# Moving the gate multiplication of w_ff2 from DVE to GpSimd in a one-core decoder layer

## The chip, the cores and the metric

The kernel runs on one core of one Trainium2 chip. The metric is the device time of one execution in microseconds; the value quoted for a kernel is the median of its runs. The engines are named as in the profile: PE is TensorE (PEld its weight loads), DVE is VectorE, ACT is ScalarE, POOL is GpSimd, SP is SyncE, and SPq is the part of SP that issues DMAs.

## What is computed

One decoder layer over 2048 tokens of 1024 channels in float32. Only its last line matters here, the squared-ReLU MLP whose result is scaled by the gate g2 and added to x:

```
mod = (c_act @ w_ada[l] + b_ada[l])[:, None, :]
sh1, sc1, g1, sh2, sc2, g2 = jnp.split(mod, N_MOD, axis=-1)
...
h = rms_norm(x, norm2_g[l]) * (1.0 + sc2) + sh2
x = x + g2 * (jnp.square(jax.nn.relu(h @ w_ff1[l])) @ w_ff2[l])
```

The gate g2 depends on the column alone, so the kernel multiplies the columns of w_ff2 (4096 x 1024) by it once and uses the scaled matrix in place of w_ff2.

## The kernel before

All work is written out by hand for each engine, with semaphores between them; each engine takes its instructions in the order in which they stand. Every float32 product is made of three products of a rounded "high" part and a "low" remainder: ACT makes the high part by a copy, DVE the low part by a subtraction.

The MLP runs twice, for the token halves hc = 0 and hc = 1 (1024 tokens each). The first matrix product takes the 4096 hidden columns in FG = 16 groups of 256. Groups 0 and 1 are plain. Groups g = 2 to 15 (`fast(g)`) use a scheme of seven products in place of eight, numbered 0 to 6, each of 12 matmuls of 128x512. In this text "product 4 of a group" is the fifth of the seven. Then eight chunks of the second matrix product follow (`chunk`, lines 2952 to 2954), which read the scaled w_ff2 from DRAM in pieces of 2 MB (`load_right`, line 893).

In one fast group DVE does, in this order:
- the square of the previous group's second ReLU (L2247) and the last of its sums (`u_sum4`, L2276), which SP stores;
- four sums of the next group's weights (`w1_sums`, L2280), once those are loaded (`load_w1`, L867, 1 MB);
- three remainders (`w1_tail`, L2296), a square (L2247) once ACT has made the ReLU of this group (L1679), two more remainders;
- `fold(0, g)` (L2393): one tile of w_ff2 is multiplied by the gate;
- L2425, which adds the bank that product 4 has finished to a kept part. Its semaphore `sum22` is what PE waits for ahead of product 6;
- a square (L2251), two remainders, L2435 (after product 5), a square, three sums (L2265, L2266, L2268);
- `fold(1, g)` (L2393): a second tile.

The folds exist in hc = 0 alone, 13 times (k = g - 2 = 0 to 12). The first tile is 128x1536 (once 128x1024), the second always 128x1024. In both halves the rest of the group is the same.

Everything goes through one DMA queue, issued by SP in its own written order. In a fast group it is: wait for the last product of the previous group (`fast_done`), `load_w1` of the next group, three sums of the previous group (L870), `store_fold(1, k-1)` (L902), a store of a square, the fourth sum, `load_fold(0, k)` (L898), a store of a square, `load_fold(1, k)`, a store of a square, `store_fold(0, k)`. `store_fold` waits on `folded`, `load_fold` on the store that empties its tile. At the start of group 15 SP waits until the stores of the first tiles are complete (L973), then issues `load_right(0)`, and behind it the first loads for the second matrix product.

In a fast group ACT copies the first weight slice of the next group (L1600, waits for `load_w1`) ahead of L1671, the copy of a bank that product 4 needs (`reseeded`).

GpSimd's list ends, before the change, with `att_sq_last` (L1203), long before the MLP. SBUF tile w_gated0 holds the first tile, w_gated1 the second; there is one buffer of each.

Of the kernel before, what the change touches and what calls it, by code (L numbers as in the profile page):

```python
# [19 lines left out]
ALU = mybir.AluOpType  # L20
# [3 lines left out]
P = 128  # L24
# [6 lines left out]
BLK = 512  # L31
# [18 lines left out]
def shared_taps(b):  # L50
# [12 lines left out]
PLAIN = 2  # L63
# [13 lines left out]
FOLDS = FAST - 1  # L77
FOLDED = ([(3 * i, min(3, 20 - 3 * i), 0) for i in range(7)] + [(3 * i, 3, 1) for i in range(6)],
          [(20 + 2 * i, 2, 0) for i in range(6)] + [(18 + 2 * i, 2, 1) for i in range(7)])
# [125 lines left out]
def trunk(nc, x, c, w_ada, b_ada, norm1_g, norm2_g, w_in, w_out, q_norm_g, k_norm_g, lam_params,  # L205
# [3 lines left out]
    with ctx:  # L209
# [3 lines left out]
        def sb(name, kb, shape, dt=F32):  # L213

            return nc.alloc_sbuf_tensor_at("sb_" + name, shape, dt, offset=base + int(kb * KB))

        def sem(name):
            return ctx.enter_context(nc.semaphore(name))
# [31 lines left out]
        gate_row = sb("gate_row", 6, [P, 2, D])  # L250
# [121 lines left out]
        stage_st, ln_st, mod2_ready = [[sem(f"{n}{s}") for s in range(2)] for n in ("stage_st", "ln_st")] + [sem("mod2_ready")]  # L372
# [23 lines left out]
        upper_done, folded = sem("upper_done"), sem("folded")  # L396
        fold_ld, fold_st = x_ld, qk_ld
# [49 lines left out]
        def att_scaling(j):  # L447

            return (att_tiles(j).rearrange("p i (a d) -> p (i a) d", d=VD),
                    ams[:, 32:48].rearrange("p (a o) -> p a o", o=1).to_broadcast([P, 16, VD]),  # L450
                    gain_sub[:, :].rearrange("p (o d) -> p o d", o=1).to_broadcast([P, 16, VD]))
# [114 lines left out]
        def x_rows(hc, t):  # L566
            return x_late(t) if hc else x_new[:, t, :]
# [48 lines left out]
        def fold_no(k):  # L616

            return 16 * (NT // 2 + k)
# [5 lines left out]
        def fold_tile(b, k):  # L624
            return w_gated[b][:, 0:FOLDED[b][k][1], :]
# [19 lines left out]
        def group_no(hc, g):  # L645
            return hc * FG + g
# [407 lines left out]
        def _(pool):  # L1054
# [128 lines left out]
            for u in range(STEPS):  # L1183
# [14 lines left out]
                if j is not None:  # L1198
# [4 lines left out]
            pool.tensor_tensor(out=att_sq_last[:, :, :], in0=att_tiles(LAST), in1=att_tiles(LAST),  # L1203
                               op=ALU.mult).then_inc(asq_ready, 1)


        @block.scalar
        def _(act):
# [534 lines left out]
        def _(dve):  # L1743
            V = nc.vector
# [264 lines left out]
            for h in range(2):  # L2009
                w0 = h * NI  # L2010
                for t in range(HT):
                    n = h * HT + t
# [26 lines left out]
                for cc, b in blocks:  # L2039
# [5 lines left out]
                                    in1=gated[:, cc, blk], op=ALU.mult).then_inc(conf_ready, 1)  # L2045
# [162 lines left out]
            y, root, gain = att_scaling(LAST)  # L2208
# [4 lines left out]
            for hc in range(2):  # L2213
                n0 = hc * HT

                for t in range(HT):
                    n = n0 + t
# [3 lines left out]
                    for cb in range(2):  # L2221
                        o, col = 2 * n + cb, slice(cb * BLK, (cb + 1) * BLK)
                        y = x_rows(hc, t)[:, col]
                        dve.wait_ge(wo_mm, o + 1)
                        V.tensor_tensor(out=wo_gated[hc][:, :], in0=psum[:, 4 + o % 4, :], in1=gate_row[:, 0, col],
                                        op=ALU.mult).then_inc(wo_read, 1)
# [6 lines left out]
                        if t == HT - 1 and cb == 0:  # L2233
                            dve.wait_ge(w1p_hi, PLAIN * hc + 1)
                            V.tensor_tensor(out=w_lo[2][:, :], in0=w1_first[hc][:, :], in1=f32(w_hi[2][:, :]),  # L2235
                                            op=ALU.subtract).then_inc(w1p_lo, 1)
# [8 lines left out]
                def square(j, b):  # L2245
                    y = u_full[j][b][:, :]
                    V.tensor_tensor(out=y, in0=y, in1=y, op=ALU.mult).then_inc(sq_ready, 1)  # L2247
# [6 lines left out]
                def fast_no(g):  # L2254
                    return FAST * hc - PLAIN + g

                def u_sums(g):

                    Gg = group_no(hc, g)
                    (a11, a21), (a12, a22) = [[u_full[j][b][:, :] for b in range(2)] for j in range(2)]  # L2260
                    s1, s2, s3, s4 = [u_sum[:, i, :] for i in range(4)]
                    dve.wait_ge(sq_ready, 4 * Gg + (4 if g < PLAIN else 3))
                    if Gg:
                        dve.wait_ge(sum_st, 48 * Gg)
                    V.tensor_tensor(out=s1, in0=a21, in1=a22, op=ALU.add).then_inc(sum_ready, 1)  # L2265
                    V.tensor_tensor(out=s3, in0=a11, in1=a21, op=ALU.subtract).then_inc(sum_ready, 1)  # L2266
                    dve.wait_ge(sum_ready, 4 * Gg + 1)
                    V.tensor_tensor(out=s2, in0=s1, in1=a11, op=ALU.subtract).then_inc(sum_ready, 1)  # L2268

                def u_sum4(g):  # L2270
                    Gg = group_no(hc, g)
                    dve.wait_ge(sq_ready, 4 * Gg + 4)
                    dve.wait_ge(sum_ready, 4 * Gg + 3)
                    if Gg:
                        dve.wait_ge(sum4_st, 16 * Gg)
                    V.tensor_tensor(out=u_sum[:, 3, :], in0=u_full[1][0][:, :], in1=u_sum[:, 1, :],  # L2276
                                    op=ALU.subtract).then_inc(sum_ready, 1)
# [15 lines left out]
                def w1_tail(g, i):  # L2293
                    hi, low, full = weights(g, i)
                    dve.wait_ge(w1_hi_ready, SLOTS * fast_no(g) + i + 1)
                    V.tensor_tensor(out=low, in0=full, in1=f32(hi), op=ALU.subtract).then_inc(w1_lo_ready, 1)  # L2296
# [21 lines left out]
                def last_comb_tail():  # L2318
                    dve.wait_ge(t_hi, 4 * hc + 4)
                    for hi, low, full in last_combined():  # L2320
                        ins = V.tensor_tensor(out=low, in0=full, in1=f32(hi), op=ALU.subtract)
                    ins.then_inc(t_lo, 1)
# [19 lines left out]
                def right_add(c, i):  # L2342

                    G = chunk_no(hc, c)
                    (r11, r12), (r21, r22) = [[right_part(j, a) for a in range(2)] for j in range(2)]
                    dve.wait_ge(right_ld, 16 * (G + 1))
                    if G:
                        dve.wait_ge(slot_lo, 2 * SLOTS * G)
                    dve.wait_ge(right_summed, 4 * G + i)
                    a, b = ((r12, r11), (r22, right_sum[0][:, :, :]), (r22, r12), (r21, right_sum[1][:, :, :]))[i]  # L2350
                    V.tensor_tensor(out=right_sum[i][:, :, :], in0=a, in1=b, op=ALU.subtract).then_inc(right_summed, 1)
# [33 lines left out]
                        ins = V.tensor_copy(y, two(side_of(s), p))  # L2385
                    ins.then_inc(part_read, 1)

                def fold(b, g):
                    k = g - PLAIN
                    if hc == 0 and k < FOLDS:  # L2390
                        y, (_, n, a) = fold_tile(b, k), FOLDED[b][k]
                        dve.wait_ge(fold_ld[b], fold_no(k + 1))
                        V.tensor_tensor(out=y, in0=y, in1=gate_row[:, 1:2, a * BLK:(a + 1) * BLK].to_broadcast([P, n, BLK]),  # L2393
                                        op=ALU.mult).then_inc(folded, 1)

                def fast(g):
                    n, last = fast_no(g), g == FG - 1
                    if g == PLAIN:
                        last_comb_tail()
                        u_sums(PLAIN - 1)  # L2400
                        u_sum4(PLAIN - 1)
                    else:
                        dve.wait_ge(fast_relu, 2 * n)
                        square(1, 0)
                        u_sum4(g - 1)
                    if last:
                        right_add(0, 0)
                        right_add(0, 1)
                    else:
                        w1_sums(g + 1)  # L2410
                        for i in range(3):
                            w1_tail(g + 1, i)
                    dve.wait_ge(fast_relu, 2 * n + 1)
                    square(0, 0)
                    if last:
                        right_add(0, 2)
                        right_add(0, 3)
                    else:
                        for i in range(3, 5):
                            w1_tail(g + 1, i)  # L2420
                    fold(0, g)
                    dve.wait_ge(fast_mm, SLOTS * n + 5)
                    dve.wait_ge(copied, n + 1)
                    dve.wait_ge(u11_st, 16 * group_no(hc, g))
                    V.tensor_tensor(out=u_full[1][1][:, :], in0=psum[:, 1, :], in1=u_part[:, :],  # L2425
                                    op=ALU.add).then_inc(sum22, 1)
                    dve.wait_ge(sum22, n + 1)
                    square_of_positive(1, 1)
                    if last:
                        tails(0, 0)  # L2430
                    else:
                        for i in range(5, SLOTS):
                            w1_tail(g + 1, i)
                    dve.wait_ge(fast_mm, SLOTS * n + 6)
                    V.tensor_tensor(out=u_full[0][1][:, :], in0=psum[:, 3, :], in1=u_part[:, :],  # L2435
                                    op=ALU.add).then_inc(sum12, 1)
                    dve.wait_ge(sum12, n + 1)
                    square_of_positive(0, 1)
                    if last:
                        tails(0, 1)  # L2440
                    u_sums(g)
                    fold(1, g)

                difference_of_halves(hc, HT - 1)
                h_tail(NT + n0 + HT - 1, h_tmp2[hc])
# [560 lines left out]
```

## Time and profile before

| what | value |
|---|---|
| median of 3 runs | 2306.15 us (2303.45 to 2309.29) |
| the profiled execution | 2303.62 us |
| its span, first to last instruction | 2301.7 us |
| PE busy | 2207.7 us, 96% of the span |
| DVE busy | 1846.1 us, 80% |
| ACT busy | 1121.8 us, 49% |
| POOL busy | 358.6 us, 16% |
| mean granted TensorE clock | 0.989 |

The page divides the span into 40 slices of 57.5 us; each digit is the busy share in tenths:

```profile
PE   7999999987999999999999999998999999999998
DVE  6548796989989886788888998877687777898887
POOL 0343043833455640000000000000000000000000
DMA  7441435130000035268888543447234444743434
```

The fast groups of hc = 0 lie at about 983 to 1259 us (slices 18 to 22), those of hc = 1 at about 1715 to 1988 us. POOL has nothing after slice 15. A row of a group of instructions gives busy time, the mean of one, and the idle time ahead of them with what ended it. A row of the waits gives the total, how often and the longest.

### The profile page before, as it was taken

To read this page: it belongs to the slowest core of one execution; us is meant where nothing else is said; L and a number is where in the kernel's file an instruction comes from. 1 tells how busy PE (TensorE), PEld (TensorE's weight loads), DVE (VectorE), ACT (ScalarE), POOL (GpSimd) and SP (SyncE) were. 2 spreads that over 40 slices of the span, in tenths; PEclk is the share of its full clock that TensorE was granted. 3 is DMA by queue.
4 is the path that set the end of the run, shared out by engine and by line. 5 is a ranking of instruction groups with operands and counts; after the bars stand their busy time and mean duration, and the time that the engine had idled before them with its cause. 6 is when DMAs were issued, how large, how long until landed. Compare 5 with 4: busy or idle time off the path is not lost. (4 is left out here: it accounts for less than half of the span.)

```text
span 2301.7 us, 29815 instructions
## 1 busy us (share of the span) xinstructions
PE 2207.7 (96%) x11258; PEld 1853.9 (81%) x11258; DVE 1846.1 (80%) x2593; ACT 1121.8 (49%) x1787; POOL 358.6 (16%) x285
## 2 busy tenths in 40 slices
PE   7999999987999999999999999998999999999998
PEld 4988897866889888878888788887887888878887
DVE  6548796989989886788888998877687777898887
ACT  4532554448888864433334545443343333545452
POOL 0343043833455640000000000000000000000000
PEclk9999999989999999999999999999999999999999
DMA  7441435130000035268888543447234444743434
GB/s 270 160 160 47 147 119 165 37 106 28 15 15 24 10 125 178 88 224 290 280 282 305 184 169 133 173 152 250 101 119 143 154 154 155 255 161 137 169 137 174
DMA packets 185738, 345.10 MB, mean 150 GB/s; under 512 B 11496, under 2 KB 83452, under 8 KB 184572
## 3 DMA queue, kind: packets, MB, share of 16 engines
q1 hardware_dynamic: 185508, 343.16, 43.9%
q8 instruction: 90, 1.47, 0.3%
q14 instruction: 52, 0.43, 0.1%
q10 hardware_dynamic: 88, 0.04, 0.0%
HBM read 236.20 MB, written 106.95 MB: 149 GB/s over the span
## 5 line engine op out<-in xcount | busy, mean ns | idle before, releaser
L2952 PE MATMUL ps<-sb_h_hi 128*128 128x512 f32 x512 | 200.1, 391 | 7.9 <-ACT ps L1710 2.6
L2954 PE MATMUL ps<-sb_h_hi,sb_h_lo 128*128 128x512 f32 x512 | 199.3, 389 | 0.0
L2953 PE MATMUL ps<-sb_h_lo,sb_h_hi 128*128 128x512 f32 x512 | 199.2, 389 | 0.0
L2918 PE MATMUL ps<-sb_h_hi,sb_w_hi 128*128 128x512 f32 x448 | 176.8, 395 | 9.1 <-DVE sb_u_full L2425 9.0
L2601 PE MATMUL ps<-sb_h_hi,sb_w_hi 128*128 128x512 f32 x448 | 177.4, 396 | 0.7 <-DVE sb_w_lo L2235 0.7
L2919 PE MATMUL ps<-sb_h_lo,sb_w_hi 128*128 128x512 f32 x448 | 175.4, 392 | 0.0
L2603 PE MATMUL ps<-sb_h_hi,sb_w_lo 128*128 128x512 f32 x448 | 174.5, 389 | 0.0
L2602 PE MATMUL ps<-sb_h_lo,sb_w_hi 128*128 128x512 f32 x448 | 174.4, 389 | 0.0
L2116 DVE TENSOR_SCALAR_CACHE_REDUCE sb_scores<-ps 128x1024 f32<-128x1024 f32 (+7 forms) x160 | 139.6, 891 | 12.4 <-PE ps L2815 6.9
L2952 PE MATMUL ps<-sb_w_hi 128*128 128x512 f32 x384 | 149.4, 389 | 0.0
L2953 PE MATMUL ps<-sb_w_lo,sb_w_hi 128*128 128x512 f32 x384 | 149.4, 389 | 0.0
L2954 PE MATMUL ps<-sb_w_hi,sb_w_lo 128*128 128x512 f32 x384 | 149.4, 389 | 0.0
L1894 DVE SCALAR_TENSOR_TENSOR ps<-sb_conf,sb_col,ps 128x512 f32<-128x512 f32 x208 | 140.4, 747 | 0.0
L2792 PE MATMUL ps<-sb_v_sb,sb_a_t 128*128 128x64 f32 x1088 | 139.1, 268 | 0.0
L2812 PE MATMUL ps<-sb_k_stack,sb_q_stack 128*128 128x512 f32 (+3 forms) x320 | 112.9, 418 | 23.1 <-DVE sb_scores L2116 18.3
L2792 PEld LDWEIGHTS ps<-sb_v_sb,sb_a_t 128*128 128x128 f32 x1088 | 134.6, 192 | 0.5 <-ACT sb_q_stack L1474 0.2
L2920 PE MATMUL ps<-sb_h_hi,sb_w_lo 128*128 128x512 f32 x336 | 131.9, 393 | 0.0
L2918 PE MATMUL ps<-sb_w_hi,sb_w_hi 128*128 128x512 f32 x336 | 130.7, 389 | 0.0
L2919 PE MATMUL ps<-sb_w_lo,sb_w_hi 128*128 128x512 f32 x336 | 130.7, 389 | 0.0
L2383 DVE TENSOR_TENSOR sb_out<-sb_out,ps 128x1024 f32<-128x1024 f32 x100 | 120.5, 1215 | 8.0 <-PE ps L2954 8.0
L1649 ACT ACTIVATE sb_h_hi<-sb_h_lo_full 128x1024 fp32r<-128x1024 f32 x64 | 67.8, 1059 | 117.8 <-DMA sb_h_lo_full<-left_scratch 117.8
L2952 PEld LDWEIGHTS ps<-sb_h_hi 128*128 128x128 f32 x512 | 96.1, 188 | 31.3 <-issue 8.6
(342 smaller groups left out, 5924.3 us busy)
## 6 DMA issues: line engine op xcount, KB each, us to landing
left_scratch<-sb_u_sum SPq DMA_DIRECT2D x128, 256.0 KB, 5.9
sb_right<-w_gated_scratch SPq DMA_DIRECT2D x16, 2048.0 KB, 8.7
sb_h_lo_full<-left_scratch SPq DMA_DIRECT2D x64, 512.0 KB, 3.8
sb_w_full<-in_w_ff SPq DMA_DIRECT2D x28, 1024.0 KB, 6.3
left_scratch<-sb_u_full SPq DMA_DIRECT2D x96, 256.0 KB, 2.3
sb_w_full<-left_scratch SPq DMA_DIRECT2D x48, 512.0 KB, 3.3
sb_w_raw<-in_w_in SPq DMA_DIRECT2D x16, 1024.0 KB, 6.0
sb_ada<-in_w_ada SPq DMA_DIRECT2D x32, 512.0 KB, 5.3
```

What stands on the lines that cost most here:

```text
L1894: ins = V.scalar_tensor_tensor(out=dst, in0=src, scalar=w, in1=dst, op0=ALU.mult, op1=ALU.add)
L2116: V.tensor_scalar(prob(u, m, c0, n), sc_pair(r)[:, 0:n], -SCALE, None, ALU.mult, ALU.min, accum_out=part_min[:, s, m, c0 // WIDE:c0 // WID ...
L2601: M(dst, ah, bh, start=(n == 0), stop=False)
L2602: M(dst, ah, bl, start=False, stop=False)
L2603: ins = M(dst, al, bh, start=False, stop=(n == last))
L2792: ins = M(psum[:, 6 + i % 2, hd * VD:(hd + 1) * VD], a_t[gn % 3][:, k * P:(k + 1) * P], v_sb[:, k0 + k, hd * VD:(hd + 1) * VD], start=(k0 ...
L2918: M(psum[:, bank, :], wh[:, k, :], rh[:, k, :], start=fresh and k == 0, stop=False, skip_group_check=True)
L2919: M(psum[:, bank, :], wh[:, k, :], rl[:, k, :], start=False, stop=False, skip_group_check=True)
L2920: ins = M(psum[:, bank, :], wl[:, k, :], rh[:, k, :], start=False, stop=k == DC // 2 - 1, skip_group_check=True)
L2952: M(dst, hi[:, k, tok], hi[:, 2 + k, :], start=fresh and k == 0, stop=False, skip_group_check=True)
L2953: M(dst, hi[:, k, tok], low[:, 2 + k, :], start=False, stop=False, skip_group_check=True)
L2954: ins = M(dst, low[:, k, tok], hi[:, 2 + k, :], start=False, stop=k == 1, skip_group_check=True)
```

## The change

`fold` and its two calls leave DVE's list. GpSimd gets, at the end of its own list, a loop over the 13 steps and the two tiles: it waits for the tile's load (`fold_ld`), multiplies the tile by the gate with the same operands in the same order, and increments `folded` as DVE did. SP's list, the tiles and the loads are unchanged.

```
@@ gpsimd, after att_sq_last
+            pool.wait_ge(mod2_ready, 2)
+            for k in range(FOLDS):
+                for b in range(2):
+                    y, (_, n, a) = fold_tile(b, k), FOLDED[b][k]
+                    pool.wait_ge(fold_ld[b], fold_no(k + 1))
+                    pool.tensor_tensor(out=y, in0=y, in1=gate_row[:, 1:2, a * BLK:(a + 1) * BLK].to_broadcast([P, n, BLK]),
+                                       op=ALU.mult).then_inc(folded, 1)
@@ vector
-                def fold(b, g):
-                    k = g - PLAIN
-                    if hc == 0 and k < FOLDS:
-                        y, (_, n, a) = fold_tile(b, k), FOLDED[b][k]
-                        dve.wait_ge(fold_ld[b], fold_no(k + 1))
-                        V.tensor_tensor(out=y, in0=y, in1=gate_row[:, 1:2, a * BLK:(a + 1) * BLK].to_broadcast([P, n, BLK]),
-                                        op=ALU.mult).then_inc(folded, 1)
-
...
-                    fold(0, g)
...
-                    fold(1, g)
```

## Rows read from the trace of the kernel before

**Rows 1.** Windows: length, busy time by engine, PE clock, DMA share, GB/s.
```profile
1005.00:1010.00 5.00, 5.00 (x20) 4.02 (x19) 4.93 (x8) 0.60 (x1) 0.00 (x0) 0.82 0.68 231
...
1035.00:1055.00 20.00, 20.00 (x89) 16.42 (x88) 16.49 (x25) 6.94 (x13) 0.00 (x0) 1.00 0.88 297
```
**Rows 2.** Waits, 980 to 1300 us (fast groups of hc 0): total, times, longest.
```profile
DVE sb_sum_full L2280 <- DMA sb_w_full<-in_w_ff: 23.6, 12, 3.1
...
PE ps L2918 <- DVE sb_u_full L2425: 6.3, 3, 4.9
```
**Rows 3.** Waits, 1700 to 2040 us (fast groups of hc 1).
```profile
DVE sb_sum_full L2280 <- DMA sb_w_full<-in_w_ff: 51.4, 12, 4.4
...
PE ps L2918 <- DVE sb_u_full L2425: 2.7, 1, 2.7
```
**Rows 4.** Line 1688, each group's last ReLU, in either half: durations, first and last start.
```profile
L1688 ACT ACTIVATE sb_u_full<-ps x14: 598/599/602, 1008.3 to 1259.3; 128x512 f32<-128x512 f32 x14
...
L1688 ACT ACTIVATE sb_u_full<-ps x14: 598/600/600, 1740.3 to 1988.1; 128x512 f32<-128x512 f32 x14
```
**Rows 5.** Timeline, first fast groups: start, length, engine, instruction, idle before it.
```profile
1001.51 1.76 DVE L2393 TENSOR_TENSOR sb_w_gated<-sb_w_gated,sb_gate_row 128x1536 f32<-128x1536 f32 x1 [0.36 <-DMA sb_w_gated<-in_w_ff]
1003.18 0.68 DVE L2425 TENSOR_TENSOR sb_u_full<-ps,sb_u_part 128x512 f32<-128x512 f32 x1
...
1008.30 0.60 ACT L1688 ACTIVATE sb_u_full<-ps 128x512 f32<-128x512 f32 x1 [8.74 <-PE ps L2920]
...
1028.38 0.60 ACT L1688 ACTIVATE sb_u_full<-ps 128x512 f32<-128x512 f32 x1 [6.50 <-PE ps L2920]
```
**Rows 6.** Timeline of one later fast group, all engines.
```profile
1091.76 0.69 DVE L2280 TENSOR_TENSOR sb_sum_full<-sb_w_full 128x512 f32<-128x512 f32 x1 [1.55 <-DMA sb_w_full<-in_w_ff]
...
1093.96 0.58 ACT L1671 ACTIVATE ps<-ps 128x512 f32<-128x512 f32 x1 [1.57 <-PE ps L2920]
...
1098.97 0.39 PE L2920 MATMUL ps<-sb_w_hi,sb_w_lo 128*128 128x512 f32 x1
...
1099.23 1.76 DVE L2393 TENSOR_TENSOR sb_w_gated<-sb_w_gated,sb_gate_row 128x1536 f32<-128x1536 f32 x1
...
1100.91 0.68 DVE L2425 TENSOR_TENSOR sb_u_full<-ps,sb_u_part 128x512 f32<-128x512 f32 x1
...
1104.83 0.38 SPq L867 DMA_DIRECT2D sb_w_full<-in_w_ff  x1
...
1106.09 0.69 DVE L2268 TENSOR_TENSOR sb_u_sum<-sb_u_sum,sb_u_full 128x512 f32<-128x512 f32 x1
```
**Rows 7.** Two lines of POOL by source: ns least/median/most, first and last start.
```profile
L1124 POOL TENSOR_TENSOR sb_gate_row<-sb_gate_row,sb_ada x21: 2352/2402/4458, 78.1 to 410.5; 128x1024 f32<-128x1024 f32 x21
...
L1157 POOL TENSOR_TENSOR sb_q_split<-sb_qk_in,sb_q_split x16: 1267/1282/1432, 472.6 to 753.9; 128x512 fp32r<-128x512 f32 x16
```
**Rows 8.** By source: POOL and DVE at 843 us, alike elsewhere, a PSUM operand.
```profile
L1203 POOL TENSOR_TENSOR sb_att_sq_last<-sb_att x1: 3875/3875/3875, 843.6 to 843.6; 128x1024 f32<-128x1024 f32 x1
...
L1201 POOL TENSOR_TENSOR sb_att_sq<-sb_att x3: 1892/1894/1894, 565.5 to 739.5; 128x1024 f32<-128x1024 f32 x3
...
L2173 DVE TENSOR_TENSOR sb_w_lo<-sb_wo_raw_late,sb_w_hi x2: 2281/3132/3983, 843.4 to 845.6; 128x2048 fp32r<-128x2048 f32 x2
...
L1873 DVE TENSOR_TENSOR sb_qkv_out<-ps,sb_small x16: 691/691/693, 53.5 to 341.4; 128x512 f32<-128x512 f32 x16
```
**Rows 9.** Timeline of the last fast group of hc 0.
```profile
1237.02 0.43 SPq L902 DMA_DIRECT2D w_gated_scratch<-sb_w_gated  x1
1240.82 0.37 SPq L893 DMA_DIRECT2D sb_right<-w_gated_scratch  x1
...
1249.94 1.22 DVE L2351 TENSOR_TENSOR sb_right_sum<-sb_right 128x1024 f32<-128x1024 f32 x1 [6.40 <-DMA sb_right<-w_gated_scratch]
...
1255.48 0.68 DVE L2425 TENSOR_TENSOR sb_u_full<-ps,sb_u_part 128x512 f32<-128x512 f32 x1
...
1256.22 0.50 PE L2918 MATMUL ps<-sb_h_hi,sb_w_hi 128*128 128x512 f32 x1 [0.68 <-DVE sb_u_full L2425]
```

## The prediction made before the result

> **What bounds the kernel now.** I read the page first (PE 96% busy), then the windows, then who waited for whom, then the timeline of single groups. In the stage that changes, the fast groups of hc = 0, PE is busy for 20.00 of 20 us at full clock [rows 1]: seven products set the pace, and another engine counts only where PE waits for it. That happens at one place: product 6 waits for DVE's L2425, 6.3 us in all with a longest of 4.9 us in hc = 0, and once for 2.7 us in hc = 1 [rows 2, 3].
>
> The second half is the same stage without folds, so it prices them. From the first group's last ReLU to the last group's it takes 1988.1 - 1740.3 = 247.8 us, 19.06 us per group; the first half takes 1259.3 - 1008.3 = 251.0 us [rows 4]. All folds after the first group therefore cost PE at most 3.2 us. DVE itself is not full: it waits 23.6 us for the weight loads in hc = 0, and 51.4 us in hc = 1 [rows 2, 3]; the difference is what the folds took of its slack.
>
> **What is removed.** In the first group L2425 follows a fold that waited 0.36 us for its load and held DVE for 1003.18 - 1001.51 = 1.67 us [rows 5]. PE is already waiting, so 2.03 us come back at once; 4.9 - 2.03 = 2.9 us are left, close to the 2.7 us of the half without folds. The slow clock after the stall stays: product 6 starts at 1003.18 + 0.68 + 0.06 = 1003.92 us and its ReLU at 1008.30 us, 4.4 us for 2.7 us of work, with the granted clock at 0.82, between the two levels of 1.2 and 2.4 GHz [rows 1, 5]. The second group lasts 1028.38 - 1008.30 = 20.08 us, 1.02 us over 19.06 [rows 4, 5]. The last lost 0.68 us to a wait for the scaled weights, not to a fold, and about 0.3 us behind it (product 6 from 1256.22 to 1259.3 us, 3.1 in place of 2.75) [rows 4, 9]. The eleven groups between lost 3.2 - 1.02 - 0.98 = 1.2 us, small delays of L2425 by the fold ahead of it (1099.23, then 1100.91) [rows 6]. Removing the folds from DVE is worth at most 2.03 + 1.02 + 1.2 = 4.25 us.
>
> **What is added: GpSimd's price.** A product of two 128x1024 tiles took it 2.40 us, one of 128x512 1.28 us [rows 7], so 1.12 us per 512 columns: 2.40 us for a second tile and, extrapolated, 3.52 us for a first of 1536, 5.92 us per group against 1.67 + 1.13 us on DVE. The Trainium skill (GPSIMD Engine Reference, section 3.1) gives 4497 ns for a two-input addition of 2048 columns, a shape that no row here has; an estimate by it is 3.37 + 2.25 = 5.6 us per group, and the end cost below would be about 0.3 us smaller.
>
> **What is added: the two engines exclude each other.** At 843 us DVE issued two subtractions of two SBUF tiles back to back, and POOL one multiplication. DVE's first took 2.28 us, unslowed. POOL's started at 843.6 and took 3.88 us in place of 1.89: it stood until about 845.6. DVE's second, from 845.6, took 3.98: it stood for 1.7 us, until POOL's end at 847.5, and then took its 2.28 [rows 8]. So one instruction runs while the other waits, and they take turns; nothing is shared. A DVE instruction with one operand in PSUM did not suffer (691 to 693 ns in a stretch where POOL worked) [rows 8]. Of DVE's 21 instructions in a fast group all but L2425 and L2435 read two SBUF tiles. The second engine is thus no free engine: 5.92 us of each group close DVE too, less what falls on L2425, L2435 or DVE's own waits.
>
> **Where this falls in a group.** Let R be the end of product 4, 1098.97 + 0.39 = 1099.36 us in the group shown [rows 6]; all times below are from R. DVE may start L2425 as late as R + 1.8: product 6 follows product 5, 2.72 us later, and needs 0.68 + 0.06 us before it. In the kernel before, L2425 is at 1.55, the last of the three sums (L2268) ends at 1106.78, that is 7.4, and `load_w1` is issued at 5.5 [rows 6]. From the last sum SP has seven DMAs to issue up to the next `load_fold(0)`, and the tile is there when the fold starts: 1099.23 + 19.06 - 1106.78 = 11.5 us.
>
> In the new kernel L2425 can start at 0 and the sums would end at 7.4 - 1.55 = 5.9. Both GpSimd instructions get in before that: they add 5.92 us, less up to 0.68 under L2425, and the sums end at 11.1 to 11.8. So the next first tile lands 11.5 us later, at 3.5 to 4.2 of the next group (now about -0.1). GpSimd waits up to 0.6 us for DVE's current instruction, works 3.52 and is ready at 7.0 to 8.3. Here is the wait that nobody removed: SP stands at `store_fold(0, k)` for it, and behind it on that queue is `load_w1`, issued now at 5.5 and then at 7.5 to 8.8. It needs 1091.76 + 19.06 - 1104.83 = 6.0 us [rows 6] and lands at 13.5 to 14.8, in place of 11.5. Two things hang on it. ACT's copy of the first slice and L1671, for product 4, need it by about 14.9 (product 4 starts 11 x 0.227 us before 1098.97, less 0.58 and 0.6). DVE needs ten instructions at 0.61 us from there to L2425, which gives 19.6 to 20.9, that is 0.5 to 1.8 of the next R, with 1.8 allowed. Both fit, with nothing over. Below, the bound is 0 us per group; above, the round trip of sums, tile, `load_w1`, L2425, sums (11.5 + 4.1 + 0.4 + 6.0 + 6.1 + 11.1 = 39.2 us for two groups, against 38.1) gives 0.5 us. I take 0.2 us, nearer to the lower end since a late sum lets the second tile slip behind it: 11 x 0.2 = 2.2 us.
>
> **The end of the stage.** In group 15 SP waits for the store of the last first tile before `load_right(0)`. The store was issued at 1237.02 and the load at 1240.82, 3.8 us later [rows 9]. The last R is 1255.54 - 2.56 = 1252.98, the one before 1233.92, so this load was issued at 6.9. GpSimd's product ends at about 3.85 + 0.3 + 3.52 = 7.7, and the load goes out at 11.5: 4.6 us later. DVE has nothing else there (it waited 6.4 us for it), and L2425 and PE, already 0.68 us late [rows 9], move one for one: a stall of 5.3 us, 4.6 more. A stall of that size brings the slow clock of the first group, 1.6 us in place of 0.3: 1.3 more.
>
> **Sum.** -4.25 + 2.2 + 4.6 + 1.3 = +3.9 us on the profiled execution, 2303.62, that is 2307.5. The median of the runs shown is 2.5 us above it; on the median I predict 2306.15 + 3.9 = 2310.0 us.
>
> **Rivals.** (B) *The tiles stay early.* If the second tile waits until after the sums, or the loads land sooner, the first tile lands near 0 and is stored as now; the end costs nothing. For it: the queue is less crowded at the new times. Against: POOL gets its turn after any DVE instruction [rows 8]. Time: 2306.15 - 4.25 = 2301.9 us. (C) *The exclusion fills DVE.* Its own work is some 13.3 us per group (16.5 in 20 us, scaled to 19.06, less 2.8 of folds, plus small gaps) [rows 1]; with 5.92 it is 19.2 us against a period of 19.06, and every wait for a load comes on top. It decides from the point at which the weights land after 14.9. PE then loses 0.7 us per group, 7.7 in all, and the drift adds 1.1 us to the end: -4.25 + 7.7 + 4.6 + 1.3 + 1.1 = +10.4, 2316.6 us. The Trainium skill (GPSIMD Engine Reference, section 3.1) keeps "use DVE for elementwise" as the rule, with GpSimd about twice as slow; the trace agrees on the factor, 2.40 against 1.22 us for 1024 columns [rows 7, 9], and this rival is what the rule would have it come to. (D) *Nothing moves.* PE's stalls shift and cancel: SP's order and the products set the end in both, within 1 us of 2306.2.
>
> **How the numbers follow.** Forecast 0.42, B 0.20, C 0.28, D 0.10. The range goes from B to somewhat over C, 2301 to 2318. A measurement of this kernel can tell about 0.3% (6.9 us) from no change: faster means under 2299.2, beyond B's bound, 0.03; slower means over 2313.1, most of C and the tail of the forecast, 0.29; the same 0.68.
>
> **What would show it.** L2425 of the first group near 1001.2 and its stall near 2.9 us; the second group near 19.1 us. DVE instructions of two SBUF tiles up to 3.5 us longer than 0.69 at 26 places, L2425 unchanged. POOL's tiles at 3.5 and 2.4 us or one DVE instruction more. The first tile's product starting some 4 us after R, `load_w1` some 2 to 3 us later than now, `load_right(0)` about 4 to 5 us later in its group, and a stall of PE of about 5 us in group 15. It is wrong if `load_w1` keeps its place, if DVE's instructions are not lengthened, or if the groups between last 19.3 us or more.

## The result and the profile after

The changed kernel takes 2310.95 us, the median of 20 runs, against 2306.1 us for 20 runs of the kernel before: a ratio of 1.0026, 95% interval 1.0017 to 1.0034. It is slower by 4.9 us: the interval lies above 1, and the difference is within the 0.3% that the prediction counts as no change. The profiled execution took 2309.93 us, its span is 2308.1 us; before it was 2303.62 and 2301.7.

The page of the kernel after, its busy times and the slices that answer to the ones shown of before:

```profile
PE 2209.2 (96%) x11258; PEld 1855.1 (80%) x11258; DVE 1871.3 (81%) x2567; ACT 1120.4 (49%) x1787; POOL 441.8 (19%) x311
...
DVE  6548796989989886799898998877687777898887
...
POOL 0443053934345630023332000000000000000000
...
DMA  7441434130000045278888544447234444743434
```

POOL has work in slices 18 to 22 now, as it should. But DVE, which gave up 26 instructions, is busy for 25 us more than before (1871.3 against 1846.1): the folds left it and its other instructions grew. All line numbers on ACT, DVE and PE differ a little from before: the last ReLU is L1696 (was 1688), the first weight slice's copy L1608 (1600), `reseeded` L1679 (1671), `sum22` L2424 (2425), its fellow L2434 (2435); GpSimd's product is L1211.

Waits in the fast groups of hc = 0, 980 to 1300 us (total, times, longest), to set against [rows 2]:

```profile
ACT sb_w_hi L1608 <- DMA sb_w_full<-in_w_ff: 43.4, 12, 5.2
DVE sb_sum_full L2288 <- DMA sb_w_full<-in_w_ff: 17.9, 10, 3.0
PEld ps L2916 <- ACT ps L1679: 8.2, 5, 2.0
PE ps L2916 <- ACT ps L1679: 6.1, 5, 1.6
PE ps L2916 <- DVE sb_u_full L2424: 5.4, 2, 2.8
```

PE's wait for `sum22` has fallen from 6.3 to 5.4 us. A new one stands beside it: five times PE waits for ACT's `reseeded` copy, and ACT for the load of the weights. That is product 4's way in, not product 6's. SP's queue (980 to 1260 us) stands for GpSimd's product, with `load_w1` behind it:

```profile
SPq L902 <- POOL sb_w_gated L1211: 35.1, 9, 4.9
```

Times from each group's last ReLU to the next one's, as in [rows 4]; for the first group it is the start of that ReLU (the sum over "middle" is that of the eleven groups between the second and the last):

| stretch of hc = 0 | before | after | difference | foreseen |
|---|---|---|---|---|
| first group (start of its ReLU) | 1008.3 | 1005.4 | -3.4: 2.9, and 0.5 by which the stage began later | -2.0 |
| second group | 20.08 | 19.04 | -1.0 | -1.0 |
| eleven middle groups | 210.88 | 218.96 | +8.1 | +1.0 |
| last group | 20.03 | 21.99 | +2.0 | +5.9 |
| sum | | | +5.6 | +3.9 |

The second half is untouched (247.6 against 247.8 us). The timeline of the first fast group, in which the old fold had held DVE [rows 5]:

```profile
1001.58 0.68 DVE L2424 TENSOR_TENSOR sb_u_full<-ps,sb_u_part 128x512 f32<-128x512 f32 x1
1002.02 6.31 POOL L1211 TENSOR_TENSOR sb_w_gated<-sb_w_gated,sb_gate_row 128x1536 f32<-128x1536 f32 x2 [154.06 <-DMA sb_w_gated<-in_w_ff]
1002.30 3.78 DVE L2259 SCALAR_TENSOR_TENSOR sb_u_full<-sb_u_full 128x512 f32<-128x512 f32 x1
1002.32 0.50 PE L2916 MATMUL ps<-sb_h_hi,sb_w_hi 128*128 128x512 f32 x1 [2.77 <-DVE sb_u_full L2424]
...
1005.38 0.60 ACT L1696 ACTIVATE sb_u_full<-ps 128x512 f32<-128x512 f32 x1 [5.31 <-PE ps L2918]
1006.00 2.88 DVE L2304 TENSOR_TENSOR sb_sum_lo<-sb_sum_full,sb_w_hi 128x512 fp32r<-128x512 f32 x1
```

L2424 starts at once, the stall is 2.77 us, and then a square of DVE that takes 0.69 us elsewhere takes 3.78: it stands until GpSimd's first product is over, runs, and the next one stands through the second product. Now a group in which time is lost, the first of the eleven. SP's issues, POOL, ACT and PE:

```profile
1023.54 6.30 POOL L1211 TENSOR_TENSOR sb_w_gated<-sb_w_gated,sb_gate_row 128x1536 f32<-128x1536 f32 x2 [15.21 <-DMA sb_w_gated<-in_w_ff]
1024.42 0.60 ACT L1696 ACTIVATE sb_u_full<-ps 128x512 f32<-128x512 f32 x1 [5.30 <-PE ps L2918]
...
1027.07 0.37 SPq L902 DMA_DIRECT2D w_gated_scratch<-sb_w_gated  x1
1027.48 0.49 SPq L867 DMA_DIRECT2D sb_w_full<-in_w_ff  x1
...
1035.45 0.63 ACT L1608 ACTIVATE sb_w_hi<-sb_w_full 128x512 fp32r<-128x512 f32 x1 [4.99 <-DMA sb_w_full<-in_w_ff]
1035.99 0.58 ACT L1679 ACTIVATE ps<-ps 128x512 f32<-128x512 f32 x1
1036.62 0.50 PE L2916 MATMUL ps<-sb_w_hi,sb_w_hi 128*128 128x512 f32 x1 [1.36 <-ACT ps L1679]
...
1045.39 0.60 ACT L1696 ACTIVATE sb_u_full<-ps 128x512 f32<-128x512 f32 x1 [5.20 <-PE ps L2918]
```

GpSimd's first product ends at about 1027.0 (1023.54 and 3.5); SP, which stood for it, issues the store of 768 KB at 1027.07 and `load_w1` 0.41 us behind. The load lands at 1035.45, 7.97 us after its issue; 5.97 us was the price in [rows 6], where the store had gone out 2.12 us ahead. ACT copies, PE starts product 4 late, and the group lasts 20.97 us.

**One number explains all eleven.** From the landing of `load_w1` to the group's last ReLU it is 9.94 us at the least (here 1045.39 - 1035.45). A group therefore lasts 19.04 us if the load lands by 9.1 us after the previous last ReLU, and longer by what it is late. Landings in the middle groups of the kernel after, counted from that ReLU, and the groups' lengths: 11.03 (20.97), 9.04 (19.10), 11.23 (21.17), 9.14 (19.10), 11.06 (21.01), 6.64 (19.04), 9.02 (19.08), 9.36 (19.31), 10.30 (20.24), 9.18 (19.14), 10.86 (20.80). Length minus landing is 9.94 to 10.06 in all but the one that came early. The issue was 0 to 3.2 us after the ReLU, and the load took 7.4 to 8.9 us, except the early one: 6.64, behind a store of 512 KB, the only first tile of 128x1024.

### The profile page after: what moved, and what is told of

The parts are those of the page before. It is cut to its first block and busy times, and to the rows that moved or that the text cites. A ratio compares the mean times of both kernels' runs of the same rounds, so it can differ in the third digit from the quotient of the medians.

```text
span 2308.1 us, 29816 instructions
## 1 busy us (share of the span) xinstructions
PE 2209.2 (96%) x11258; PEld 1855.1 (80%) x11258; DVE 1871.3 (81%) x2567; ACT 1120.4 (49%) x1787; POOL 441.8 (19%) x311
## 5 line engine op out<-in xcount | busy, mean ns | idle before, releaser
L1211 POOL TENSOR_TENSOR sb_w_gated<-sb_w_gated,sb_gate_row 128x1024 f32<-128x1024 f32 (+1 forms) x26 | 83.1, 3217 | 315.0 <-DMA sb_w_gated<-in_w_ff 315.0
```

## The experiments

Below, "middle" is the sum of the eleven middle groups and "last" the last group, read as above. Ratios are to the kernel before, timed in the same sessions.

**Store behind the load.** `store_fold(0, k)` is moved from the end of SP's iteration to behind the next `load_w1`, so that SP no longer waits for GpSimd ahead of it.

```
                     if PLAIN < g < FG - 1:
                         load_w1(hc, g + 1)
+                    if hc == 0 and g > PLAIN:
+                        store_fold(0, g - PLAIN - 1)
...
-                    if folds:
-                        store_fold(0, k)
```

> The changed kernel with one move in SP's list: the store of each first tile goes out behind load_w1 of the next group instead of ahead of it. GpSimd's work and the mutual exclusion with DVE are untouched. Theory Q (the queue: SP stands at the store for GpSimd's product and load_w1 is late for it): load_w1 returns to about 5.5 us after the end of product 4, the eleven middle groups go from 219.0 us back to 210 to 211, and the median falls by about 8 us from the changed kernel's 2310.95 to some 2303. Theory X (the exclusion fills DVE): the middle groups stay within 1 us of 219.0 and the median near 2310. In both the last group of the first half stays some 3 us too long, since its load of the scaled weights still waits for the last first tile.

Measured: 2303.07 us, 0.9987 (0.9971 to 1.0003); middle 209.44, eleven times 19.04; last 23.71. Under the changed kernel by 7.9 us. In the middle groups `load_w1` goes out with the ReLU and lands 5.3 to 6.4 us later. GpSimd still works, and still holds up DVE, in each of these groups. So the exclusion alone costs PE nothing there: the cause that rival C gave is out, and what costs is SP's wait for GpSimd with `load_w1` behind it.

**Almost no product.** GpSimd multiplies only 8 columns of each block of a tile; the rest of the multiplication is left out. This is the bound of what can be had.

```
-                    pool.tensor_tensor(out=y, in0=y, in1=gate_row[:, 1:2, a * BLK:(a + 1) * BLK].to_broadcast([P, n, BLK]),
+                    pool.tensor_tensor(out=y[:, :, 0:8], in0=y[:, :, 0:8],
+                                       in1=gate_row[:, 1:2, a * BLK:a * BLK + 8].to_broadcast([P, n, 8]),
```

> The changed kernel with GpSimd multiplying eight columns of each row block only; the rest of the multiplication is left out. It is the bound: no work on DVE and next to none on GpSimd. Second group 19.06 us, middle groups 209.7 to 210 us, last group at most 20.0; median 2300 to 2302. If it is above 2305, the gain that I read from the first half (4.25 us and up to 1.4 us of clock) was not there.

Measured: 2298.93 us, 0.9970 (0.9956 to 0.9983); second 19.04, middle 209.43, last 19.05. PE's stall in the first group is 2.8 us in place of 4.9, and the other thirteen take 3.5 us less (250.99 - 247.52): 5.6 us of the 6.8 of the medians lie in the groups. It is more than the 4.25 us foreseen by the last group's 1.0 us, which is had here too, and 0.3 us in the middle.

**GpSimd as long, but without reads.** Each product is replaced by writes of ones on GpSimd (the multiplication is left out).

```
-                    pool.tensor_tensor(out=y, in0=y, in1=gate_row[...]..., op=ALU.mult).then_inc(folded, 1)
+                    link(pool.memset(y, 1.0))
+                    link(pool.memset(y, 1.0))
+                    pool.memset(y[:, :, 0:BLK // 2], 1.0).then_inc(folded, 1)
```

> The changed kernel with GpSimd's product replaced by memsets of the same tile that take about the same time (two and a half passes, some 3.5 us for a first tile and 2.4 for a second); the multiplication is left out. They write SBUF and read nothing. SP's list is that of the changed kernel. If the price is GpSimd's duration alone (3.5 us in place of 1.7 ahead of the store), the store of the first tile is as late as in the changed kernel and the middle groups stay near 219 us. If it is the mutual exclusion of the reads, DVE's instructions keep 0.69 us, the three sums end near 5.9 us after product 4, the tile lands early, and the middle groups fall to 210 us; median some 2301 to 2303.

Measured: 2305.47 us, 0.9995 (0.9984 to 1.0005); second 20.11, middle 213.62, last 21.12. DVE by form over 980 to 1260 us (busy, mean ns), first of this kernel:

```profile
L2305 DVE TENSOR_TENSOR sb_w_lo<-sb_w_full,sb_w_hi 128x512 fp32r<-128x512 f32 x56 | 37.2, 685 | 0.0
...
L2260 DVE SCALAR_TENSOR_TENSOR sb_u_full<-sb_u_full 128x512 f32<-128x512 f32 x28 | 19.4, 692 | 1.0
```

then of the changed kernel:

```profile
L2304 DVE TENSOR_TENSOR sb_w_lo<-sb_w_full,sb_w_hi 128x512 fp32r<-128x512 f32 x56 | 53.7, 980 | 0.0
L2259 DVE SCALAR_TENSOR_TENSOR sb_u_full<-sb_u_full 128x512 f32<-128x512 f32 x26 | 44.2, 1700 | 0.9
L2304 DVE TENSOR_TENSOR sb_sum_lo<-sb_sum_full,sb_w_hi 128x512 fp32r<-128x512 f32 x42 | 40.9, 999 | 0.0
L2273 DVE TENSOR_TENSOR sb_u_sum<-sb_u_full,sb_u_full 128x512 f32<-128x512 f32 x14 | 18.0, 1284 | 0.4
...
L2424 DVE TENSOR_TENSOR sb_u_full<-ps,sb_u_part 128x512 f32<-128x512 f32 x13 | 8.9, 685 | 0.2 <-PE ps L2918 0.2
```

GpSimd's writes, some 3.5 and 2.4 us a tile, do not touch DVE; its two-operand products do, and the instruction with a PSUM operand is spared, as foreseen. The 210 us of the expectation did not come: without the exclusion 5.3 of the 9.5 us by which the middle exceeds 209.44 are gone, and 4.2 us stay. The exclusion had its part by making the sums, and so the tiles and the store, late. The rest: the sums are early again and so are the tiles, and `load_w1` goes out only 0 to 1.4 us after the ReLU, but with the store 0.4 us ahead in ten of twelve groups it takes 8.3 to 9.4 us. The landing was more than 9.4 us after the ReLU in three of the middle groups, and these are the long ones.

**Only the first tile on GpSimd**, the second on DVE behind its sums (one semaphore for each tile).

```
-                for b in range(2):
+                for b in (0,):
...
                     u_sums(g)
+                    fold(1, g)
```

> Half the change: the first tile on GpSimd, the second on DVE in its old place behind the sums (a semaphore for each). The exclusion closes DVE for 3.5 us before the sums in place of 5.9. By the round trip the sums end at 9.4 us after product 4, the next first tile lands at 1.8 and is ready at 5.3 to 5.9, so load_w1 is at most 0.5 us late: middle groups 209.7 to 211 us, last group near 20.5, median 2302 to 2304. If any GpSimd product costs as much as both do, the middle groups stay near 219.

Measured: 2309.8 us, 1.0017 (1.0007 to 1.0026); second 20.05, middle 219.59, last 23.90. The expectation of 209.7 to 211 missed by 9 us. It was worked out with `load_w1` taking 6 us; the trace has 8.1 to 9.2 in all groups but the one with the 512 KB store (7.13), issued 0.4 to 2.6 us after the ReLU. Less work on GpSimd did not help at all as long as the first tile's product stood ahead of the store.

**Only the second tile on GpSimd**, the first on DVE ahead of `sum22`, as before.

```
-                for b in range(2):
+                for b in (1,):
...
+                    fold(0, g)
                     dve.wait_ge(fast_mm, SLOTS * n + 5)
```

> The other half: the second tile on GpSimd, the first on DVE in its old place, ahead of L2425. The round trip now goes through DVE's wait for the tile: last sum, 11.5 us to the tile, 1.7 us of product, L2425, 5.9 us to the sums and up to 2.4 us of exclusion among them, 21.4 us against a period of 19.06. By the theory of the round trip the groups take 20 to 21.4 us and the median is 2317 to 2335, slower than the full change. If the exclusion costs only what it takes from DVE's free time, DVE has less blocked time than in the full change and the median is at or under 2308.

Measured: 2309.5 us, 1.0012 (1.0000 to 1.0024); second 19.07, middle 214.54, last 20.13. The loss is where it was expected, at product 6, but smaller, 0.46 us per middle group (214.54 less 209.44, by 11) and not 1 us or more. One of the lossy groups:

```profile
1078.42 1.76 DVE L2401 TENSOR_TENSOR sb_w_gated<-sb_w_gated,sb_gate_row 128x1536 f32<-128x1536 f32 x1 [0.24 <-DMA sb_w_gated<-in_w_ff]
1080.10 0.68 DVE L2433 TENSOR_TENSOR sb_u_full<-ps,sb_u_part 128x512 f32<-128x512 f32 x1
```

DVE waits for the tile, folds, and only then comes to `sum22`, for which PE waits. The round trip of the expectation fits (the second tile's product delays DVE's sums, and these the tile), but at half its price or less. The median is in neither of the two ranges of the expectation. `load_w1` takes 5.4 to 6.5 us in eleven of the twelve groups, with the store some 2 us ahead or more; in the twelfth, the one shown, the store went out 0.48 us ahead of it and it took 8.2.

**Both folds on DVE, behind its sums**, none on GpSimd, and the store behind `load_w1`: does the engine matter at all?

```
-                    fold(0, g)
                     dve.wait_ge(fast_mm, SLOTS * n + 5)
...
                     u_sums(g)
+                    fold(0, g)
                     fold(1, g)
```

> The kernel before (both multiplications on DVE), with the first tile's multiplication moved behind the three sums of its group, next to the second one, and the store of the first tile behind load_w1 of the next group. No GpSimd at all. If what was to be gained lay in the multiplication ahead of L2425 and not in DVE's load, this takes all of it (3.4 to 5.5 us with the clock) without the price of the exclusion: second group 19.06, middle groups 209.7 to 210.5 us, and only the last group longer by 2 to 4 us since its store is later. Median 2303 to 2304 by that; 2306 or more if DVE is too full for both at that place.

Measured: 2304.77 us, 0.9991 (0.9979 to 1.0002); middle 209.44, last 24.78. The middle is that of the store-behind-the-load kernel to the last digit; the last group is 4.8 us longer than before, where 2 to 4 were expected. What the folds cost before was their place ahead of `sum22`, not their 2.8 us.

**`load_right(0)` waits for one store less**, in both variants; DVE takes the missing wait ahead of its fourth sum, the first that reads the last first tile.

```
-                            sp.wait_ge(fold_st[0], fold_no(FOLDS))
+                            sp.wait_ge(fold_st[0], fold_no(FOLDS - 1))
...
+                    if G == 0 and i == 3:
+                        dve.wait_ge(fold_st[0], fold_no(FOLDS))
```

> As e1, and load_right(0) waits for one first tile fewer (its rows don't need the last one); DVE waits for the last store ahead of its fourth sum of right instead, whose tile lies where the last first tile lay. If the late load_right(0) is what stretches the last group, that group falls from 22.0 us to about 19.1 and the median is 2.9 us under e1, near 2300. If something else (the loads of the left operand, DVE's own list) holds it, it stays above 21 us.

> e6 with the earlier load_right(0) of e7. All stalls of PE in the fast groups of the first half except the first group's (2.8 us) should be gone: from the first group's last ReLU to the last group's 247.8 to 248.5 us as in the second half, and a median of 2300 to 2301, below both kernels. If the exclusion was no real price, e7 gives the same time; if it was, e7 is slower than this one.

Measured: 2301.19 us, 0.9975 (0.9962 to 0.9988), on GpSimd; 2301.37 us, 0.9979 (0.9967 to 0.9991), on DVE; middle 209.44 in both, last 23.48 and 24.46. The last group did not shorten. GpSimd's version, SP and DVE in the last group:

```profile
1237.44 0.37 SPq L902 DMA_DIRECT2D w_gated_scratch<-sb_w_gated  x1
1237.91 0.43 SPq L893 DMA_DIRECT2D sb_right<-w_gated_scratch  x1
...
1248.70 1.23 DVE L2361 TENSOR_TENSOR sb_right_sum<-sb_right 128x1024 f32<-128x1024 f32 x1 [5.44 <-DMA sb_right<-w_gated_scratch]
```

The load is issued 2.9 us earlier in its group than in the store-behind-the-load kernel (1.8 against 4.8 us after the ReLU), but it stands 0.47 us behind the store and takes 10.8 us in place of 8.0: it lands 12.6 us after the ReLU, there 12.8. What the wait gave, the transfer took, the same exchange as with `load_w1`. The medians are lower all the same, by 1.9 and 3.4 us, of which the groups show only 0.2 and 0.3 us. The intervals of the ratios overlap, and where the rest is from stays open.

**`load_right(0)` ahead of that store.** On top of the wait for one store less, the order on SP in group 15 is exchanged.

```
                         load_right(0)
+                        if hc == 0:
+                            store_fold(0, FOLDS - 1)
```

> The kernel e1_store_late (GpSimd multiplies, first tile stored behind load_w1), and in group 15 load_right(0) goes out ahead of the store of the last first tile, which it doesn't read for its first three sums; DVE waits for that store ahead of the fourth. If load_right stood behind that store's wait and its 768 KB (it was issued 7 us or more into the group and took 10.8 us), it is now issued some 5.5 us after product 4's end and lands 9 us later, 14.5 to 15, before it is wanted: last group 19.0 to 19.8 us in place of 23.5 to 23.7, all thirteen 247.5 to 248.5, median 2296.5 to 2299.5 (0.9958 to 0.9972 of the kernel before). Rival: what held the last group is the exclusion of DVE by GpSimd's last products or the fourth sum's wait: last group 22 us or more, median 2300.5 to 2303.

> The same order of SP's queue, with both multiplications on DVE behind its three sums and none on GpSimd (e6_dve_late with load_right(0) ahead of the last first tile's store). If the engine no longer matters once the queue's order is mended, this one comes within 1.5 us of e11_pool_right_first, median 2296.5 to 2300, last group 19.0 to 19.8 us, middle 209.4. If GpSimd's share is worth something of its own, it is 2 us or more behind e11; if the exclusion costs something of its own, 2 us or more ahead.

Measured: 2298.17 us, 0.9966 (0.9954 to 0.9979), on GpSimd; 2297.01 us, 0.9965 (0.9952 to 0.9977), on DVE; in both all thirteen groups last 19.04 us, 247.52 in all, the bound. GpSimd's version:

```profile
1236.05 0.37 SPq L893 DMA_DIRECT2D sb_right<-w_gated_scratch  x1
1237.15 0.37 SPq L902 DMA_DIRECT2D w_gated_scratch<-sb_w_gated  x1
```

These two gain most over both kernels: 0.34% faster than before, 0.6% faster than the change (0.9966 by 1.0026). The engine that multiplies makes no difference to the time that the runs show. It does to DVE's slack. The same 200 us with GpSimd, then with DVE multiplying:

```profile
1030.00:1230.00 200.00, 200.00 (x884) 165.58 (x884) 192.17 (x224) 72.02 (x130) 67.19 (x22) 1.00 0.86 290
...
1030.00:1230.00 200.00, 200.00 (x884) 165.62 (x883) 170.22 (x242) 70.25 (x128) 0.00 (x0) 1.00 0.84 292
```

The third busy time is DVE's: 192.2 against 170.2 us. With GpSimd's help DVE is nearly full, since it also stands while GpSimd reads.

**Late as in the change, but load first.** SP still waits for GpSimd's product, then issues `load_w1`, and the store behind it. This takes lateness and company apart.

```
                     if PLAIN < g < FG - 1:
+                        if hc == 0:
+                            sp.wait_ge(folded, 2 * (g - PLAIN - 1) + 1)
                         load_w1(hc, g + 1)
+                    if hc == 0 and g > PLAIN:
+                        store_fold(0, g - PLAIN - 1)
...
-                    if folds:
-                        store_fold(0, k)
```

> The changed kernel with one exchange on SP's queue: SP still waits for GpSimd's first product of the group, but then issues load_w1 first and the 768 KB store behind it. load_w1 is issued as late as in the changed kernel, give or take the 0.4 us of one issue; only what goes out ahead of it differs. Theory T (the transit of load_w1 grew because the store went out 0.4 us ahead of it): load_w1 lands 6.0 to 6.4 us after its issue in place of 7.7, product 4 no longer waits for ACT's copy L1679 or by under 0.5 us, the eleven middle groups take 209.5 to 212 us in place of 218.96; the last group is as in the changed kernel or up to 2 us longer (22 to 24); median 6 to 8.5 us under the changed kernel, 2302.5 to 2305. Rival W (the late issue alone is what costs): landing less than 0.5 us earlier in its group, middle groups 217 to 219, median 2309 to 2311.

Measured: 2310.7 us, 1.0027 (1.0017 to 1.0038); second 19.04, middle 214.40, last 26.24. One of its groups:

```profile
1163.43 0.38 SPq L867 DMA_DIRECT2D sb_w_full<-in_w_ff  x1
1163.86 0.58 SPq L902 DMA_DIRECT2D w_gated_scratch<-sb_w_gated  x1
...
1169.85 0.63 ACT L1610 ACTIVATE sb_w_hi<-sb_w_full 128x512 fp32r<-128x512 f32 x1 [4.74 <-DMA sb_w_full<-in_w_ff]
```

The load takes 6.3 to 6.6 us in eleven of twelve groups (6.86 in the first): the transit was the store's doing. That gives 4.6 of the 9.5 us by which the change's middle exceeds 209.44. But both theories of the expectation were wrong in being alone. The load now goes out later, by 1.1 to 4.4 us after the ReLU (0 to 3.2 in the change): the store is a little later, so the tile is free later, is loaded later and multiplied later, and SP waits longer for it, 6.5 us at the longest. The other 5.0 us are this lateness. (At the change's own issue times, 3.2 us after the ReLU at the most, a load of 6.4 us would have landed at 9.6, against the limit of 9.1.) At the end `load_right(0)` waits for a store that is later too, PE stands 5.1 us, and the median gains nothing.

The law of the landing holds in this kernel, in the memset kernel and in the first-tile-on-GpSimd kernel as in the changed one: in all 48 groups of the four, second and middle, the length is the greater of 19.04 us and the landing plus 9.95 us, within 0.06 us. It does not hold where PE waits for `sum22` instead, as in the kernel before and with only the second tile on GpSimd.

## Why the prediction came out as it did

The total was foreseen at +3.9 us and is +4.9; the direction and the queue on which the new wait arises were right. That the size came out was luck: the middle was wrong by 7.1 us one way, the end by 3.9 and the first group by 1.4 the other, and they largely cancelled.

**What is removed: right.** The first group's stall is 2.77 us for 2.9 foreseen, the second group lasts 19.04. The first gained 1.4 us more than foreseen, 1.3 of them since the slow clock that had followed the stall did not come this time (product 6's start to the ReLU: 3.06 us, before 4.38). That was read as certain ("the slow clock after the stall stays") and is not (below). The run with almost no product shows all of the gain, down to 247.52 us.

**GpSimd's price: right.** The undisturbed 128x1536 took 3.51 us (3.52 foreseen), 128x1024 2.40. The estimate from the Trainium skill (GPSIMD Engine Reference, section 3.1) of 3.37 us for the first was 0.14 us too low.

**The exclusion: right, and less harmful than rival C had it.** The changed kernel's product by form:

```profile
L1211 POOL TENSOR_TENSOR sb_w_gated<-sb_w_gated,sb_gate_row 128x1536 f32<-128x1536 f32 x12 | 44.4, 3701 | 302.1 <-DMA sb_w_gated<-in_w_ff 302.1
L1211 POOL TENSOR_TENSOR sb_w_gated<-sb_w_gated,sb_gate_row 128x1024 f32<-128x1024 f32 x14 | 39.2, 2802 | 12.9 <-DMA sb_w_gated<-in_w_ff 12.9
```

0.2 and 0.4 us over the undisturbed times. On DVE the three forms that grew took 29.8 (L2304, 98 of them), 26.2 (L2259) and 8.3 us (L2273) more than at 684 to 692 ns each, 64 us in 13 groups, 4.9 us a group for 5.92 of GpSimd. Yet whenever the queue's order was mended every middle group lasted 19.04 us. DVE had the room, though little was left: 7.8 of 200 us in the first of the two windows above.

**The middle: the step that failed is the transit of `load_w1`.** The prediction let it go out at 7.5 to 8.8 us after R, the end of product 4; measured it went at 5.5 to 8.7 (the ReLU lies 5.5 us after R). It then gave it "6.0 us" from [rows 6], and wrote "both fit, with nothing over". It took 7.4 to 8.9 us, since the product that delays the load also brings the store's 768 KB to within 0.4 us of it. With a landing up to 16.7 us after R, against a limit of 14.6 (14.9 foreseen), five of the eleven lost 1.2 to 2.1 us each, on ACT's path to product 4. In place of 2.2 us the late queue cost 9.5 (218.96 less 209.44). That is more than the 7.7 us that rival C had put on the middle; its point of decision was the right one, weights landing after the limit. Its cause, a full DVE, was not: the store-behind-the-load kernel excludes it. The alternation of long and short groups fits the round trip over two groups that the prediction had put at 39.2 us, and that takes 40.1 in the first of them (20.97 + 19.10); no run isolates it.

**The end: right mechanism, too large.** The last first tile's product does hold back `load_right(0)`:

```profile
1244.24 0.43 SPq L902 DMA_DIRECT2D w_gated_scratch<-sb_w_gated  x1
1248.06 0.37 SPq L893 DMA_DIRECT2D sb_right<-w_gated_scratch  x1
...
1256.04 1.23 DVE L2359 TENSOR_TENSOR sb_right_sum<-sb_right 128x1024 f32<-128x1024 f32 x1 [4.19 <-DMA sb_right<-w_gated_scratch]
...
1261.58 0.68 DVE L2424 TENSOR_TENSOR sb_u_full<-ps,sb_u_part 128x512 f32<-128x512 f32 x1
```

The load goes out 4.7 us after the ReLU (1243.38), against 1.6 before (1240.82 less 1259.3 - 20.03) [rows 4, 9]: 3.1 us later where 4.6 were foreseen, as GpSimd began the last first tile at 1239.80, 1.9 us after R, and not at 3.85. It takes 8.0 us where 9.1 were taken over, so it lands 2.0 us later, and the group is 2.0 us longer. The prediction had kept the transit as before here as well, and here it was shorter; the store was 3.8 us ahead in both, and no run shows why. The slow clock, 1.3 us, did not come.

**B, C, D.** B (early tiles) is out: the first tile's product began 1.4 to 4.7 us after R, 4.6 in the group shown (1023.54, R at 1024.42 - 5.5), in place of -0.1. Its time, 2301.9, is what the four kernels with an earlier `load_right(0)` reach or pass. D is out, the stalls did not cancel but moved to product 4.

## What to carry to other kernels

When work moves to a slower engine, look first for the in-order queue that waits for its result and for what stands behind that wait; here that was the whole loss of the middle groups, and one exchange of two issues was worth more than the choice of the engine. Do not carry over a transfer's duration from a trace in which its neighbours on the queue went out at another distance: what is issued just ahead belongs to its price. For each load, find the latest landing that costs nothing (here 9.1 us after the last ReLU); as long as no other wait holds PE, the landing alone then gives the length of a group, whichever engine the profile names as the one that waited.

## What the runs showed of the hardware

**A load issued just behind a large store lands later.** 1 MB by `load_w1` took 5.2 to 6.6 us where it goes ahead of the store (up to 7.1 in the second groups), 5.4 to 7.5 with the store 2 us ahead (8.4 in one second group), 6.6 and 7.1 with 512 KB 0.5 us ahead, 7.4 to 9.4 with 768 KB 0.4 to 0.5 us ahead. The 2 MB of `load_right(0)` took 7.9 to 9.1 us with a store 3.5 to 4.1 us ahead, 8.8 and 8.9 ahead of it, 10.8 with 768 KB 0.47 us ahead. That the store causes it is shown for `load_w1`, by the last experiment above.

**The slow clock after a stall comes sometimes.** PE stood 2.77 us in the first group of the changed kernel and 2.66 in its last, and the granted clock stayed at 1.00 (2.4 GHz). With a stall of 2.76 us in hc = 1 of the same execution it fell. From the fast groups of hc = 0 on, the thirteen traces have 27 stalls of 2.60 to 2.79 us: behind 13 the clock fell, behind 14 it did not. Windows of the changed kernel, in its first group and in hc = 1 (length, PE, PEld, DVE, ACT, POOL busy, then PEclk):

```profile
1005.00:1010.00 5.00, 5.00 (x24) 4.14 (x23) 5.00 (x4) 1.18 (x2) 3.33 (x2) 1.00 0.62 189
...
1738.00:1746.00 8.00, 5.24 (x17) 4.13 (x17) 7.79 (x13) 1.12 (x2) 0.00 (x0) 0.79 0.18 68
```

Matmuls of 0.39 us took 0.63 in the slow stretch, and from product 6's start to the ReLU it was 4.6 us in place of 3.1. In the same stretches it also fell behind stalls of 1.82, 2.07 and 2.21 us, and not behind one of 1.95; behind every one of 3.04 to 5.14 us it fell. That is 1.5 us either way in a single execution, as much as some of the terms that a prediction here is made of.
